# Depthwise convolution split over two engines, and an expert kernel's first dots ahead of the turned numbers

### What is the reference?

```python
def conv_module(a, b, dw_w, dw_b, ln_g, ln_b, proj_w):      # 31 taps over 512 channels
    h = a * jax.nn.sigmoid(b)
    h = lax.conv_general_dilated(h, dw_w[:, None, :], window_strides=(1,),
        padding=[(CONV_WIDTH - 1, 0)], dimension_numbers=("NWC", "WIO", "NWC"),
        feature_group_count=CONV_DIM) + dw_b
    h = jax.nn.silu(layernorm(h, ln_g, ln_b))
    return h @ proj_w

def block_fn(xb):          # in peer: 8 heads, 16 of 16384 experts each
    s = jnp.einsum("thpd,hpkd->thpk", q, sub_keys)
    s_top, i_top = lax.top_k(s, PEER_TOPK)
    ...
    expert = ia * PEER_NKEYS + ib
    gate = jax.nn.softmax(c_top, axis=-1)
    u = jnp.take(u_tab, expert, axis=0)
    act = jax.nn.gelu(jnp.einsum("thkd,td->thk", u, xb))
    w = gate * act
    return jnp.einsum("thk,thkd->td", w, jnp.take(v_tab, expert, axis=0))

xn = rmsnorm(h, norm_mix_g)
a, b, q, k, v, g, gate_c, gate_r = jnp.split(xn @ w_in, SPLIT_POINTS, axis=-1)
merged = sigmoid(gate_c) * conv_module(a, b, ...) + sigmoid(gate_r) * retention(q, k, v, g, ...)
h = h + merged @ w_out
h = h + peer(rmsnorm(h, norm_ffn_g), ...)                    # then the final rmsnorm
```

### What does the change do?

Two of the four convolution blocks stay ahead of the gate products on VectorE. The third is cut into its taps: five after the scores of each of the four retention heads, and the other eleven after the last head. The fourth block moves to GpSimd, two taps after each weight piece from piece 7 on, each tap a product into a spare buffer and a sum; it begins once VectorE has signalled h_kept, which is ahead of its first block. The mean waits for both semaphores. In the expert part group 0's keep_turned moves from ahead of its dots to behind dot 4, and the six background projections are drained beside dots 6 to 11 instead of 0 to 5.

```diff
@@ -44,6 +44,7 @@
 IN_FLIGHT = 4
 EPS = 1e-6
 AHEAD = 30
+CONV_AT = 7
 HEADS_FROM = 22
 LOWEST = -3.4e38
 GROUP_ROWS = 8
@@ -357,9 +358,10 @@
         swapped, swap_used = sem("swapped"), sem("swap_used")
         gsig_ready, gsig_used = sem("gsig_ready"), sem("gsig_used")
         p_ready = sem("p_ready")
+        h_kept, pool_step = sem("h_kept"), sem("pool_step")
         pv_ssq, og_done = sem("pv_ssq"), sem("og_done")
-        conv_done, centered, squared, scaled, conv_sig, conv_act = (
-            sem(n) for n in ("conv_done", "centered", "squared", "scaled", "conv_sig", "conv_act"))
+        conv_done, last_conv_done, centered, squared, scaled, conv_sig, conv_act = (
+            sem(n) for n in ("conv_done", "last_conv_done", "centered", "squared", "scaled", "conv_sig", "conv_act"))
         merged, h_ready, h_ssq, xn2_ready = (sem(n) for n in ("merged", "h_ready", "h_ssq", "xn2_ready"))
         x_again = sem("x_again")
         scores_ready = sem("scores_ready")
@@ -611,7 +613,8 @@
 
             project("gr", 0, 8, range(1))
             project("gc", 0, 9, range(NT))
-            pe.wait_ge(conv_done, CT)
+            pe.wait_ge(conv_done, CT - 1)
+            pe.wait_ge(last_conv_done, 1)
             bank = open_bank("mean", 0)
             product(bank, [(ones, cv[:, c, :]) for c in range(CT)]).then_inc(unit_done, 1)
             project("gc", 1, 10, range(NT))
@@ -1069,10 +1072,12 @@
             def convolve(c):
 
                 link(TS(cv[:, c, :], hb[:, c, 0:T], cw[:, c, 0:1], cb[:, c:c + 1], ALU.mult, ALU.add))
+                yield
                 for w in range(1, TAPS):
                     ins = STT(cv[:, c, :], hb[:, c, w:w + T], cw[:, c, w:w + 1], cv[:, c, :], ALU.mult, ALU.add)
                     if w < TAPS - 1:
                         link(ins)
+                        yield
                 ins.then_inc(conv_done, 1)
 
             for h in range(HEADS):
@@ -1083,8 +1088,11 @@
                     rotate(n, "k", h, i, k_t[:, h, a:b], a, b)
                     n += 1
             wait_emptied(dve, "a", CT - 1, 1)
-            for c in range(CT - 1):
-                convolve(c)
+            dve.sem_inc(h_kept, 1)
+            for c in range(2):
+                for _ in convolve(c):
+                    pass
+            third = convolve(2)
             for n in range(2):
                 for t in range(NT):
                     u = n * NT + t
@@ -1107,6 +1115,8 @@
                         TT(p_buf[0:rows, h % 2, a:a + T - first], bank[0:rows, 0:T - first], dk[0:rows, h, d0:d0 + T - first], ALU.mult).then_inc(emptied["dve"], 1)
                         wait_emptied(dve, "sc", h, j)
                         dve.sem_inc(p_ready, 1)
+                    for _ in range(5):
+                        next(third, None)
                 if h > 0:
                     g = h - 1
                     for i in range(NT):
@@ -1119,11 +1129,13 @@
                         wait_emptied(dve, "pv", g, i)
                         dve.sem_inc(og_done, 1)
 
-            convolve(CT - 1)
+            for _ in third:
+                pass
 
 
             bank = wait_unit(dve, "mean", 0)
-            dve.wait_ge(conv_done, CT)
+            dve.wait_ge(conv_done, CT - 1)
+            dve.wait_ge(last_conv_done, 1)
             for c in range(CT):
                 ins = TT(cv[:, c, :], cv[:, c, :], bank, ALU.subtract)
                 ins.then_inc(centered, 1)
@@ -1328,15 +1340,16 @@
                 STT(xn2[:, t, :], X[:, t, :], stat[:, 42:43], g2, ALU.mult, ALU.mult).then_inc(y_out, 1)
 
             dve.wait_ge(gates_moved, 1)
-            keep_turned(0)
             for h in range(GROUPS):
                 restart_chain()
                 routes = itertools.chain(*(route(group) for group in routed_in(h)))
                 pieces = 2 if len(routed_in(h)) > 1 else 1
                 for k in range(TOP):
                     dot(h, k)
-                    if h == 0 and k < 8:
-                        dve_beside_ahead(k)
+                    if h == 0 and k == 4:
+                        keep_turned(0)
+                    if h == 0 and k >= 6:
+                        dve_beside_ahead(k - 6)
                     if h > 0 and k == 2:
                         dve_beside(h * QUARTERS - 2)
                     if h > 0 and k == 5:
@@ -1364,10 +1377,35 @@
         @block.gpsimd
         def _(pool):
 
+            def convolve_last():
+
+                c, steps = CT - 1, 0
+                pool.wait_ge(h_kept, 1)
+                pool.wait_ge(tables_in, 16 * 8)
+                for w in range(TAPS):
+                    taken = hb[:, c, w:w + T]
+                    if w == 0:
+                        nc.gpsimd.tensor_scalar(cv[:, c, :], taken, cw[:, c, 0:1], cb[:, c:c + 1], ALU.mult, ALU.add).then_inc(pool_step, 1)
+                    else:
+                        nc.gpsimd.tensor_scalar(squares[:, w % 2, :], taken, cw[:, c, w:w + 1], None, ALU.mult).then_inc(pool_step, 1)
+                        pool.wait_ge(pool_step, 2 * w)
+                        ins = nc.gpsimd.tensor_tensor(cv[:, c, :], cv[:, c, :], squares[:, w % 2, :], ALU.add)
+                        if w == TAPS - 1:
+                            ins.then_inc(last_conv_done, 1)
+                        else:
+                            ins.then_inc(pool_step, 1)
+                    yield
+
+            last_taps = convolve_last()
             for p in range(PIECES):
                 raw, high, low = piece(p)
                 pool.wait_ge(whi_ready, p + 1)
                 nc.gpsimd.tensor_tensor(low, raw, high, ALU.subtract).then_inc(wlo_ready, 1)
+                if p >= CONV_AT:
+                    for _ in range(2):
+                        next(last_taps, None)
+            for _ in last_taps:
+                pass
 
             wait_emptied(pool, "g", 1, NT - 1)
             nc.gpsimd.iota(small["iota"], pattern=[[1, TOP]], base=0, channel_multiplier=0, allow_small_or_imprecise_dtypes=True).then_inc(iota_set, 1)
```

### What did one profiled run look like?

The page is one execution under the profiler, slowest core; times in us unless marked ns, Lnnn a source line. Parts: engine busy times, 40 slices in busy tenths (PEclk is TensorE's granted clock), DMA queues, the critical chain, the costliest instruction groups (busy, mean ns, idle before and its releaser), DMA issues.

```text
span 1957.8 us, 16168 instructions
## 1 busy us (share of the span) xinstructions
PE 1106.2 (57%) x4912; PEld 558.3 (29%) x4912; DVE 1284.8 (66%) x2917; ACT 325.7 (17%) x936; POOL 1192.4 (61%) x1054
## 2 busy tenths in 40 slices
PE   6999596988668674555655433344333334333333
PEld 5988454665323222222222100011000001000000
DVE  3289658334786675676667877777777777777541
ACT  4232132211201012111211100010100002100001
POOL 2333114102466565777777777777777777777773
PEclk8999797989889787777787655555555665665566
DMA  5222113458789889999999999999999999999996
GB/s 189 87 87 86 43 43 129 153 207 287 292 328 401 329 322 361 394 396 399 387 370 377 356 362 400 404 408 405 407 400 405 407 403 405 409 406 367 376 380 237
DMA packets 185430, 616.94 MB, mean 315 GB/s; under 512 B 17904, under 2 KB 20208, under 8 KB 185216
## 3 DMA queue, kind: packets, MB, share of 16 engines
q0 software_dynamic: 147456, 536.94, 70.9%
q1 hardware_dynamic: 37888, 78.97, 11.1%
HBM read 613.74 MB, written 2.10 MB: 315 GB/s over the span
## 4 chain that ended last, share of the span: by engine, by line
POOL 40%; PE 24%; issue 15%; DMA 11%; DVE 9%; ACT 2%; POOLq 0%; SPq 0%; DVEq 0%; ACTq 0%
POOL arena L1401 21%; POOL arena L1395 19%; PE bank L502 14%; DMA arena<-in_peer_v,arena 10%; DVE arena L1073 7%; PE bank L739 6%; PE bank L551 2%; DMA arena<-in_peer_u,arena 1%; PE bank L597 1%; PE bank L511 1%; ACT arena L795 0%; ACT arena L781 0%; DMA arena<-in_x 0%; DVE arena L1296 0%; ACT arena L967 0%
## 5 line engine op out<-in xcount | busy, mean ns | idle before, releaser
L739 PE MATMUL bank<-arena 128*32 128x512 f32 x2048 | 409.8, 942 | 739.6 <-DMA arena<-in_peer_v,arena 689.2
L1296 DVE CUSTOM_DVE_ANT_0 arena<-arena 128x1024 bf16<-128x1024 f32 x512 | 627.3, 1225 | 286.4 <-DMA arena<-in_peer_u,arena 273.1
L1401 POOL DMA_INDIRECT arena<-in_peer_v,arena x512 | 546.5, 1067 | 226.8 <-issue 141.8
L1395 POOL DMA_INDIRECT arena<-in_peer_u,arena x512 | 531.1, 1037 | 249.3 <-issue 152.8
L739 PEld LDWEIGHTS bank<-arena 128*32 128x32 f32 x2048 | 79.8, 146 | 970.0 <-issue 915.6
L502 PE MATMUL bank<-arena 128*128 128x512 f32 (+4 forms) x960 | 312.9, 481 | 22.9 <-DVE arena L1073 15.4
L1370 POOL TENSOR_TENSOR w_low<-w_whole,w_high 128x2048 fp32r<-128x2048 f32 x24 | 111.8, 4663 | 247.2 <-ACT w_high L825 247.2
L502 PEld LDWEIGHTS bank<-arena 128*128 128x128 f32 (+1 forms) x960 | 166.6, 201 | 176.7 <-issue 126.9
L1073 DVE SCALAR_TENSOR_TENSOR arena<-arena 128x512 f32<-128x512 f32 x120 | 137.2, 1144 | 4.3
L956 ACT ACTIVATE arena<-arena 128x16 f32<-128x16 f32 x32 | 6.9, 215 | 656.1 <-DVEq L1313 656.1
L795 ACT ACTIVATE arena<-bank 128x512 f32<-128x512 f32 (+4 forms) x100 | 49.9, 511 | 387.0 <-PE bank L502 308.0
(11 more groups left out here) (130 smaller groups left out, 1096.0 us busy)
## 6 DMA issues: line engine op xcount, KB each, us to landing
w_whole<-in_w_in SPq DMA_DIRECT2D x11, 2048.0 KB, 7.9
arena<-in_peer_wq SPq DMA_DIRECT2D x8, 2048.0 KB, 14.1
arena<-in_ret_proj SPq DMA_DIRECT2D x4, 2048.0 KB, 11.9
arena<-in_w_out SPq DMA_DIRECT2D x4, 2048.0 KB, 14.5
arena<-in_peer_u,arena POOLq DMA_INDIRECT x512, 6.5
arena<-in_peer_v,arena POOLq DMA_INDIRECT x512, 6.5
arena<-in_conv_proj SPq DMA_DIRECT2D x2, 2048.0 KB, 11.1
arena<-in_w_in SPq DMA_DIRECT2D x2, 2048.0 KB, 12.8
```

Of the source, the lines that this page charges most:

```text
L739: last = nc.tensor.matmul(y[n][32 * c:32 * c + 32, :], lhs_w[:, k, :], v_ring[:, k % SLOTS, n * N:(n + 1) * N], start=False, stop=False)
L1296: nc.vector.tensor_tensor_reduce(out=junk, in0=u_ring[:, k % SLOTS, :], in1=xn2[:, group // PH, :], scale=1.0, scalar=0.0, op0=ALU.mult, o ...
L1395: nc.gpsimd.indirect_dma_start(u_ring[:, k % SLOTS, :], None, peer_u, bass.IndirectOffsetOnAxis(experts[:, at:at + 1], 0)).then_inc(u_in[k ...
L1401: nc.gpsimd.indirect_dma_start(v_ring[:, k % SLOTS, :], None, peer_v, bass.IndirectOffsetOnAxis(turned_e[:, at:at + 1], 0)).then_inc(v_in[ ...
```

### How long did it take before?

| | before |
|---|---|
| time, median of 3 runs | 1960.55 us (1958.92 to 1962.78) |
| the profiled execution | 1959.58 us, span 1957.8 us |
| TensorE busy (matmul) | 1106.2 us, 57% |
| VectorE busy | 1284.8 us, 66% |
| ScalarE busy | 325.7 us, 17% |
| GpSimd busy | 1192.4 us, 61% |
| HBM traffic over the span | 315 GB/s |
| matmuls of the v rows (L739) | 409.8 us in 2048 |
| splits of the weight pieces on GpSimd (L1370) | 111.8 us in 24 |
| convolution taps on VectorE (L1073) | 137.2 us in 120 |

### Faster or slower?

The edit saved 0.57% of the run time.

| | before | after |
|---|---|---|
| time, median of 20 runs each | 1954.06 us | 1941.02 us |
| ratio after / before, 95% interval | | 0.9943 [0.9915, 0.9971] |
| the profiled execution, its span | 1959.58 us, 1957.8 us | 1949.2 us, 1947.4 us |
| VectorE busy | 1284.8 us | 1274.8 us |
| GpSimd busy | 1192.4 us | 1289.3 us |

A forecast was written before the change was run, and what follows sets the result against it. It took TensorE's waits for a weight split, the last taps and route 1 as the bound, with gathers bounding the rest: 12 us gained, 8 lost, so -4 us and 1957 us, range 1946 to 1968.

The forecast's parts named there:

- 12 us gained in the expert part: Expert part: route 1 ends near 484 instead of 499.6, group 1's turn and GpSimd's gathers start sooner; 12 us gained.
- 8 us lost in the convolution: Convolution to mean: gates 0 to 10 us later, last GpSimd tap 1 to 3 us later; together 8 us lost.
- TensorE would be free at 486 us: Expert part: TensorE, free at 486 us, turns group 1 some 13 us sooner.
- the earlier start of the dots and the moved drains: Head 0: five dots start near 452 us without the turn; dots 0 to 5 no longer wait for six projections.
- the gate products 0 to 10 us late: VectorE ahead of the gates: they begin 0 to 10 us later than before.
- 26 to 35 us lost and 24 freed: Before the gates: moving the third block frees 24 us; some 16 GpSimd taps make VectorE stand 26 to 35.
- a GpSimd product at 0.5 to 1.1 us: GpSimd's convolution taps: a 512-column product costs 0.5 to 1.1 us, beside 1.1 us for a sum.
- The tail: Ahead of the mean: last GpSimd tap follows the split that blocked VectorE at 329.96, so starts 1 to 3 us later.
- The v projection: GpSimd waits for h_kept before its next split: v projection some 12 us late, hidden by the 20.1 us wait.

The follow-up runs named there:

- the head 0 part alone: Kernel before with only keep_turned(0) moved behind dot 4 and six background projections drained beside dots 6 to 11: 1931.2 us against 1947.2, ratio 0.9909.

### Why was the prediction right in its direction and wrong in its sum?

The main cause of the measured gain is that VectorE no longer drains the six background projections between head 0's first dots: with the drains moved alone, the stretch from the first gather to the first sum of v rows fell from 88.4 to 74.3 us, which is 14.1 of the 16.1 us that the whole change takes off it. The forecast was a change of -4 us, made of 12 us gained in the expert part and 8 us lost in the convolution, and a time of 1957 us. Measured were a ratio of 0.9943, 11 us (6 to 17), and 1941.02 us.

**The expert part, forecast 12 us gained: the step that failed, by size.** The mechanism was the one forecast: dots 0 to 5 run without waiting for TensorE's projections, the route of group 1 ends sooner (39.3 us behind the first gather instead of 54.7), and TensorE goes from its sixth projection straight into the turn of group 1's experts. But from the first gather to the first sum of v rows the kernel took 88.4 us before and 72.3 after: 16.1 us, not 12. 13.6 us of it is the earlier turn (54.9 us behind the first gather before, 41.3 after). The forecast had said that TensorE would be free at 486 us where it had turned at 499.8, called that 13 us, and then counted 12 without a reason. The other 2.5 us were not forecast. Before, TensorE stood still for 13.7 us ahead of the turn; the granted clock was 0.68 of full speed in that stand, with no matmul in it, and 0.92 in the 30 us behind it. After, with no stand, it was 1.00 over the same work. The two small matmuls of the turn took 0.58 us behind the stand and 0.29 without it, and the 48 matmuls behind the turn 23.11 us and 20.85. The Trainium skill (TensorE: Matmul & The Clock Gate, Part 1: The HAM clock gate) says that the clock has two levels, 1.2 GHz after idling and 2.4 GHz after sustained work. The trace agrees: the turn's matmuls took twice as long behind the stand. With the head 0 part alone the kernel was 18 us faster (ratio 0.9909), and the stretch from gather to sum took 71.9 us.

**Which half of it.** The forecast told the earlier start of the dots and the moved drains in one breath. They are not equal. With the drains moved alone, gather to first sum fell by 14.1 us (ratio 0.9944); with the turned numbers moved alone it did not fall at all (ratio 0.9996), because VectorE then reached the first drain sooner and waited 17.13 us there. The early start is worth 2.4 us once the drains are out of the way.

**The convolution part, forecast 8 us lost: 7.1 us at the first gather, but by another way, so that the agreement of the two numbers is luck.** With this part alone the kernel took 1.0047 times as long (9 us), the first gather 6.7 us late. The forecast had the gate products 0 to 10 us late (its own terms, 26 to 35 us lost and 24 freed, give 2 to 11); they came 1.2 us early (220.62 instead of 221.84). It put a GpSimd product at 0.5 to 1.1 us, a price that no row showed, and took all of a product and a sum as time in which VectorE stands. The product is dearer, 2.00 us beside VectorE and 1.56 alone, but costs VectorE little: a whole GpSimd tap costs 1.2 us. With GpSimd's taps left out, the two VectorE blocks took 72.7 us instead of 95.2. So the 24 us freed were met by some 18 us of interference and some 4 us for one more split: that step held in kind and was too dark in size.

**The retention heads, of which the forecast said nothing: some 4 us longer.** From the last gate product to TensorE's next weight piece the kernel took 41.9 us before and 46.1 after, so the 1.7 us by which the last gate product was early had turned into 2.4 us late. With GpSimd's taps left out the stretch was still 47.1 us, so those taps are not the cause. What is left is the 20 taps of the third block that VectorE now runs between the heads, some 19 us, while TensorE waits 2.2 us for VectorE where it had not waited. No run moves these taps alone, so this cause is argued and not shown.

**The tail, forecast 1 to 3 us later: 9.5 us later.** The mean started at 344.45 instead of 334.93 (334.9 to 336.7 in four profiles with the old convolution). TensorE was ready for it 2.1 us later, and then waited 22.8 us where it had waited 15.4. The forecast let the last GpSimd tap follow a split that runs at its old time. In fact GpSimd worked without a gap from 292.95 on, splits of 4.5 to 5.1 us each with two taps of 2.8 to 3.6 us behind each (one behind the last), and the split of piece 22 was itself 7.1 us late (336.97 instead of 329.83). With the remaining taps run under the retention heads, where GpSimd has 36 us idle, the wait was gone, the first gather stood 14.6 us sooner than in the changed kernel, and the kernel took 0.9842 of the time of before, 31 us less: this tail was the loss of the convolution part, and more. Some nine of the 22.8 us came back, since the heads ran longer.

**The v projection, forecast 12 us late and hidden: right.** TensorE waited 12.1 us for its first piece, and in exchange less for the later one; all waits for splits summed to 19.8 us, against 22.1.

**Absolute time.** The kernel before took 1954.06 us in the comparison, 6.5 us below the 1960.55 us that the forecast was built on. 11 us off 1960.55 would be 1949.5, within the range of 1946 to 1968; the measured 1941.02 is outside by both, the gain that was too small and the lower start. The lower start is the luck of three draws and no step of the argument.

What stays open, beside the heads: the few microseconds between the 9.0 us at the first sum of v rows and the 11 us of the ratio; they lie within the interval.

### What carries over to other kernels?

Where an engine runs its program in order and a drain of another engine's slow results stands between its own short tasks, every task behind it runs at the slow engine's pace; move the drains behind the work that others wait for, and only then is an earlier start of that work worth anything. When work is moved to an idle engine, look at the busiest stretch of that engine and not at its mean load: with two of these taps behind every weight piece they queued at the end and the first gather was 7 us late, and with the rest of them in one idle gap it was 7.5 us sooner than in the kernel before. Price the new neighbour on both sides, what its instructions take and what they cost the engine beside it; for a GpSimd tap these were 3.5 and 1.2 us.

### What did the runs show of the hardware?

A GpSimd tap and the engine beside it. The timeline of GpSimd in the changed kernel, with VectorE waiting for ScalarE, gives the price of each without a neighbour:

```profile
229.34 1.56 POOL L1390 TENSOR_SCALAR arena<-arena 128x512 f32<-128x512 f32 x1
230.98 1.28 POOL L1392 TENSOR_TENSOR arena<-arena 128x512 f32<-128x512 f32 x1
```

A product with a number per partition costs more (1.56 us) than a sum of two tensors (1.28), though it reads one tensor less. The one instruction that multiplies and adds in one, tap 0, took only 1.00 us; there is one of it in a run, and no run says why it is so cheap. Beside VectorE the product takes 2.00 us and the sum 1.51. The Trainium skill (SBUF — State Buffer, Who interferes with whom) says that a VectorE instruction with two inputs in SBUF contends with a GpSimd instruction that reads SBUF, for ports that one of them locks. For the splits the trace agrees (beside a split of 4.94 us a VectorE tap took 4.88 us instead of 0.76), and for the sums too (beside one of 1.51 us a tap took 1.66). For the products it does not agree that one shuts the other out for its length: in the 2.00 us of the product at 133.52, VectorE ran a tap of 1.07 us to its end and began another, which took its usual 0.76. The measurement says that such a product holds VectorE for 0.3 us. The starts and lengths of GpSimd's instructions in a profile are rough, so the 0.3 us is too; that a tap begins and ends within a product is seen at each of the 15 products that run beside the two VectorE blocks.
